# Splitting weights up to two units beyond each place, in place of one, in a two-block float32 transformer kernel

**Profile.** The page is one execution under the profiler, slowest core; times in us unless marked ns, Lnnn a source line. Parts: engine busy times, 40 slices in busy tenths (PEclk is TensorE's granted clock), DMA queues, the critical chain, the costliest instruction groups (busy, mean ns, idle before and its releaser), DMA issues.

```text
span 2979.4 us, 37367 instructions
## 1 busy us (share of the span) xinstructions
PE 2955.5 (99%) x13294; PEld 2429.6 (82%) x13294; DVE 2013.4 (68%) x2103; ACT 1730.2 (58%) x2453; POOL 493.1 (17%) x422
## 2 busy tenths in 40 slices
PE   9999999999999999999999999999999999999998
PEld 7887888888888888888877778888888888888887
DVE  6667654566667777676779996655566666666666
ACT  6776645547655555555665666554557555555555
POOL 1000110110034243320247660110000000000000
PEclk9999999999999999999999999999999999999999
DMA  7656666656666666666756555666666666666664
GB/s 244 183 156 179 202 193 203 199 183 200 194 192 220 194 219 192 222 220 196 253 183 199 178 184 180 209 207 211 204 203 186 199 196 191 194 192 193 194 190 162
DMA packets 298828, 588.43 MB, mean 198 GB/s; under 512 B 18448, under 2 KB 18464, under 8 KB 298336
## 3 DMA queue, kind: packets, MB, share of 16 engines
q1 hardware_dynamic: 292336, 563.61, 61.2%
q0 software_dynamic: 5952, 22.77, 2.4%
q10 hardware_dynamic: 432, 0.62, 0.1%
HBM read 574.35 MB, written 12.58 MB: 197 GB/s over the span
## 4 chain that ended last, share of the span: by engine, by line
PE 92%; DVE 4%; issue 1%; ACT 1%; DMA 1%; POOL 0%; SPq 0%; DVEq 0%; ACTq 0%
PE banks L1691 92%; DVE wlo L1095 2%; DMA raw<-in_w_in 1%; ACT whi L602 1%; DVE W L1488 0%; DVE W L1480 0%; PE banks L1694 0%; DVE banks L1481 0%; DVE banks L1483 0%; ACT L602 0%; ACT W L602 0%; ACT G L602 0%; DVE W L1348 0%; POOL W L508 0%; SPq L387 0%
## 5 line engine op out<-in xcount | busy, mean ns | idle before, releaser
L1095 DVE TENSOR_TENSOR wlo<-raw,whi 128x1024 fp32r<-128x1024 f32 x1048 | 1393.7, 1335 | 884.9 <-ACT whi L602 878.1
L602 ACT ACTIVATE whi<-raw 128x1024 fp32r<-128x1024 f32 x1048 | 1107.2, 1060 | 1052.9 <-PE banks L1691 939.7
L1691 PE MATMUL banks<-whi,Y 128*128 128x512 f32 x4800 | 1484.6, 389 | 0.3 <-DVE W L1176 0.2
L1691 PEld LDWEIGHTS banks<-whi,Y 128*128 128x128 f32 x4800 | 901.1, 188 | 188.2 <-issue 0.9
L1691 PE MATMUL banks<-wlo,Y 128*128 128x512 f32 x2400 | 933.7, 389 | 0.0
L1691 PE MATMUL banks<-whi,XH 128*128 128x512 f32 x1792 | 708.7, 395 | 14.5 <-DVE wlo L1095 14.5
L1691 PE MATMUL banks<-whi,XL 128*128 128x512 f32 x1792 | 699.6, 390 | 0.0
L1691 PE MATMUL banks<-wlo,XH 128*128 128x512 f32 x1792 | 699.5, 390 | 0.0
L1691 PEld LDWEIGHTS banks<-wlo,Y 128*128 128x128 f32 x2400 | 450.6, 188 | 93.1
L1691 PEld LDWEIGHTS banks<-whi,XH 128*128 128x128 f32 x1792 | 337.3, 188 | 96.8 <-issue 15.3
L1691 PEld LDWEIGHTS banks<-whi,XL 128*128 128x128 f32 x1792 | 337.2, 188 | 72.0
(11 more groups left out here) (252 smaller groups left out, 1220.0 us busy)
## 6 DMA issues: line engine op xcount, KB each, us to landing
raw<-in_w_in SPq DMA_DIRECT2D x384, 512.0 KB, 4.0
raw<-in_w_mlp_up SPq DMA_DIRECT2D x128, 512.0 KB, 4.0
raw<-in_w_mlp_down SPq DMA_DIRECT2D x128, 512.0 KB, 3.7
raw<-in_w_mlp_in SPq DMA_DIRECT2D x128, 512.0 KB, 3.8
raw<-in_w_mlp_out SPq DMA_DIRECT2D x128, 512.0 KB, 3.7
raw<-in_w_branch SPq DMA_DIRECT2D x80, 512.0 KB, 4.3
raw<-in_w_out SPq DMA_DIRECT2D x64, 512.0 KB, 4.4
tables<-G POOLq DMA_DIRECT2D x8, 1024.0 KB, 8.3
```

The source lines that it names most:

```text
L602: return nc.scalar.activation(out_, in_, f, **kw)
L1095: tt(wlo[:, i % RING, :], raw[:, i % RING, :], whi[:, i % RING, :].bitcast(F32), ALU.subtract)\
L1691: return nc.tensor.matmul(out_, l, r, start=start, stop=stop, **kw)
```

**Old kernel.**

| | before |
|---|---|
| median of 3 runs | 2980.73 us (2979.28 to 2980.91) |
| profiled execution, its span | 2979.4 us |
| TensorE busy | 2955.5 us (99%) |
| VectorE busy | 2013.4 us (68%) |
| ScalarE busy | 1730.2 us (58%) |
| GpSimd busy | 493.1 us (17%) |
| low parts (line 1095), 1048 of them | 1393.7 us, mean 1335 ns |
| high parts (line 602, `whi`), 1048 of them | 1107.2 us, mean 1060 ns |
| mean DMA rate | 198 GB/s |

**Computes.**

```python
def first_block(x, ...):
    xn = rms_norm(x, norm_mix_g[l])
    proj = xn @ w_in[l]
    ...
    branches = jnp.einsum('bskw,kwd->bskd', ys, w_branch[l])
    gates = jax.nn.sigmoid(gate_logits.reshape(b, s, N_BRANCH, d))
    merged = jnp.sum(gates * branches, axis=2)
    x = x + merged @ w_out[l]
    h = rms_norm(x, norm_mlp_g[l]) @ w_mlp_up[l]
    x = x + jnp.square(jax.nn.relu(h)) @ w_mlp_down[l]
    return x

def second_block(x, ...):
    proj = rmsnorm(x, norm1_g[l]) @ w_in[l]
    ...
    merged = jnp.sum(gates * br, axis=2)
    x = x + merged @ w_out[l]
    x = x + jnp.square(jax.nn.relu(rmsnorm(x, norm2_g[l]) @ w_mlp_in[l])) @ w_mlp_out[l]
    return rmsnorm(x, final_g)
```

**Change tried.** In the three loops over the places of a block (two on ScalarE, one on VectorE), the splits are brought up to the place and one more unit beyond it before the side steps. The first eight places of the first block, and those before them, keep the old depth, and a cap keeps the splits from running into the units of the MLP loop.

```diff
@@ ScalarE
                 for p_ in range(-1 if bi_ == 0 else -8, u0[b, "m"] - u0[b, "a"] - 32):
-                    hi_upto(u0[b, "a"] + p_ + 1)
+                    hi_upto(u0[b, "a"] + p_ + (1 if b == blocks[0] and p_ < 8 else 2))
                     for g in gens:
                         g.upto(p_)
                 boundary = [Steps(x_moves(b)), Steps(x_hi(b, "m")), Steps(norm(b, "m"))]
                 for p_ in range(u0[b, "m"] - u0[b, "a"] - 32, u0[b, "m"] - u0[b, "a"] + 8):
-                    hi_upto(u0[b, "a"] + p_ + 1)
+                    hi_upto(min(u0[b, "a"] + p_ + 2, u0[b, "m"] + 8))
                     for g in gens:
                         g.upto(p_)
                     for g in boundary:
@@ VectorE
                 for p_ in range(-1 if b == blocks[0] else -8, u0[b, "m"] - u0[b, "a"] + 8):
-                    lo_upto(u0[b, "a"] + p_ + 1)
+                    lo_upto(min(u0[b, "a"] + p_ + (1 if b == blocks[0] and p_ < 8 else 2), u0[b, "m"] + 8))
                     for g in gens:
                         g.upto(p_)
                     for g in boundary:
```

**Outcome.** The edit cost 1.4% of the run time.

The changed kernel takes 3020.66 us (4 runs, 3019.69 to 3023.07) against 2980.82 us for the kernel before (4 runs): a ratio of 1.0137, 95% interval 1.0125 to 1.0148. It is 40 us slower. The forecast was 2984 us with a range up to 2991 us.

The account below looks back on a forecast made before the run. The prediction took TensorE to bound the kernel, busy for 2955.5 of 2979.4 us. It summed 2980.7 - 5 (recovered waits) + 9 (delayed steps) to about 2984 us, range 2976 to 2991.

Parts of the forecast that it names:

- by a unit: At side steps that directly followed TensorE's freeing of a ring slot: one more split ahead delays them 2.72 us.
- three places: First gates' sigmoids, down-projection adds at the turn to block 2, fourth output add before each MLP: delay makes TensorE wait.
- The gain in this stretch: State-space stretch of block 2: about half of 6.0 us of TensorE's waits for weight splits would be recovered.
- The delays that were priced: Later side steps at three places, plus possible bank waits at the last down projections: 9 us of cost in the sum.
- the first product bank: First gates: four sigmoids come a unit later, so TensorE waits some 2.7 us more for this bank.
- the fourth output add before each MLP: Before each MLP: this add is delayed like the down-projection add, costing about 1 us, twice.
- the turn to block 2: Down-projection add starts about 2.4 us later, costing 1.3 us; three like it about 0.6 us each: 3.1 us.
- accumulator banks: Last down projections: bank waits may add 1 us.
- gain in block 1: Late side step holding back the next unit: most of a 2.4 us TensorE wait would be recovered.
- its 3.7 us: TensorE's waits for weight splits near 200 to 330 us, part of 14.5 us in all.
- The other side: Delayed steps keep slack, split waits outside the start vanish: 8 to 9 us faster, about 2972 us; faster by over 0.2%: 0.09.

**Why the prediction was wrong.**

**The main cause.** The kernel became 40 us slower, and 36 us of it come from the queue of loads in block 2. The loads are issued in program order, and in every five places there are two state-space table loads, which wait for GpSimd to finish an old state. Splitting two units ahead makes ScalarE and VectorE ask, before the attention steps of a place, for the weight unit whose load stands right behind the first of these (the even one). Moving the table loads one place later, with the depth of two kept, gave 2984.29 us in place of 3020.66 us; moving only the even ones gave 2984.55 us, and only the odd ones 3024.34 us. Moving them one place earlier in the old kernel, with its depth of one, gave 3014.89 us. ScalarE's waits for raw weights between 1500 and 1870 us were 47.0 us before, 113.2 us in the changed kernel and 48.7 us with the table loads later.

**It is a loop through four engines.** With ScalarE alone two ahead, the kernel took 2991.71 us, and the table loads waited 155.6 us, as before. With VectorE two ahead as well they waited 218.6 us. The state-space step then stands behind one more low part, and behind a late one where the load is held up. Counted from TensorE's start on the unit of the place, the even-numbered states are ready after 9.4 us on average, in place of 5.1 us, and so the next table load holds the weights up for longer. VectorE's order is not the only way into this: in the old kernel with the table loads one place earlier they waited 219.4 us.

**The step that failed.** The prediction said that a delayed side step is held back "by a unit", 2.72 us, because ScalarE waits for TensorE to free a ring slot, and that three places can't bear this. That took the raw unit as always landed. In the state-space stretch it is not: the old kernel's ScalarE already waited for raw units 20 times there, 47.0 us in all (28 times and 113.2 us in the changed kernel), and the old queue of loads waited 155.9 us for states. These waits did little harm (6.0 us of TensorE's waits in this stretch), because ScalarE came to such a unit only after the attention step of the place before it. The prediction never asked where in the queue of loads the newly wanted unit stands.

**The gain in this stretch fell with it.** The prediction took half of the 6.0 us of waits for low parts in block 2's mixers as a gain. In the changed kernel the waits of TensorE there sum to 32.0 us (14.8 + 8.6 + 3.5 + 2.3 + 1.6 + 1.2), 26 us more. The granted clock fell too, to 0.97, 0.96 and 0.99 in the three 100 us from 1600 us on, where it was 1.00; an estimate from these means is 3 + 4 + 1 = 8 us. Together that is 34 of the 36 us. The Trainium skill, on the page "TensorE: Matmul & The Clock Gate", section "What's actually happening", says that the clock is binary, 1.2 or 2.4 GHz, and drops after idling; the means under 1.00 beside long waits agree with it.

**The delays that were priced.** Their sizes were nearly right. A wait of 2.7 us was expected for the first product bank, after the four sigmoids of the gates; it measured 2.9 us. About 1 us was expected twice for the fourth output add before each MLP; the two measured 1.9 us together. For the turn to block 2, 3.1 us of waits before transposes and 1 us for accumulator banks were expected; the trace has 1.8 us and 1.1 us, and 1.2 us without a releaser.

**Whose order makes these delays.** The prediction put the first of them on ScalarE, whose sigmoids come a unit later. With ScalarE alone two ahead they come as late, and TensorE does not wait for any of the three: neither for the first product bank, nor for the output adds, nor at the turn. The MLP loop of block 1 then starts 7.4 us earlier than in the old kernel, in place of 3.0 us. It takes VectorE's second unit ahead as well: its low part needs a split that ScalarE makes only after the four sigmoids, and the first gate product stands behind it and starts at 313.70 us, in place of 308.31 us. So here the size was right and the path only in part.

**Luck in the forecast for the rest.** The forecast for all but the queue, 2984 us, is what the kernel took with the table loads one place later (2984.29 us), and with the old depth kept in block 2's mixers (2984.38 us). Part of that agreement is luck. The gain of about 3 us that was expected in the mixers did not come in the first of these runs (TensorE's waits there are 7.0 us, 6.0 us before), and the gain in block 1 was larger by more than that.

**The gain in block 1 was larger.** About 2.4 us was expected, and TensorE stood 7.0 us ahead at the last gate before the products. The wait of 2.4 us for a late low part is gone, and with it two shorter ones of 1.0 and 0.3 us between 200 and 236 us, which the prediction had in its 3.7 us but did not count as a gain. TensorE's busy time from 40 to 250 us rose by as much, from 208.66 to 210.00 us. About 1.7 us came from the clock, which the last section shows. Some 1.5 us of the 7.0 us stay unexplained.

**The other side.** The prediction named faster as the strongest other outcome, and gave slower by over 0.2% a chance of 0.28. The side that came true was not the likely one, and its size (40 us, where the range allowed 10) lay outside of the range.

**What to carry to other kernels.**

Before running further ahead on a shared ring, write down for each place which load brings the newly wanted piece, and what stands ahead of it in the same queue; a load that waits on computed data turns every load behind it into a dependent of that computation. Put such a conditional load behind all pieces that are wanted before the steps which release it. Waits that cost nothing in the old profile (here 47.0 us of ScalarE for weights and 155.9 us of the queue for states) are the places to look, since a reorder of one unit can move them ahead of a critical step. Choose the depth for each engine by itself, too: here ScalarE one more unit ahead brought 7.4 us up to the first MLP, and VectorE's one more unit gave 4.4 us of it back. ScalarE alone ahead, with the old depth in block 2's mixers, was not run.

**What the runs showed of the hardware that was not expected.**

A wait of TensorE of 2.4 us cost more than itself. In the kernel before, the granted clock and TensorE's busy time around the wait that ended at 259.3 us (windows as above):

```profile
256.00:260.00 4.00, 1.60 (x7) 1.01 (x7) 1.78 (x3) 4.00 (x5) 0.00 (x0) 1.00 0.04 16
260.00:264.00 4.00, 4.00 (x14) 3.22 (x13) 4.00 (x7) 1.77 (x2) 0.00 (x0) 0.57 0.77 220
```

The mean granted clock of the 4 us after the wait was 0.57, so most of them ran at the lower of the two levels, 1.2 GHz, and about 4.00 x (1 - 0.57) = 1.7 us of work were lost in addition (an estimate from this row). In the changed kernel the wait is gone and the clock is 1.00 there:

```profile
260.00:264.00 4.00, 4.00 (x19) 3.31 (x18) 3.35 (x5) 3.98 (x5) 0.00 (x0) 1.00 0.85 252
```

Not every wait of this length does that. In the changed kernel the wait of 2.93 us for the first product bank ends at 315.04 us, and the clock stays at 1.00 (the same columns):

```profile
312.00:316.00 4.00, 1.07 (x5) 0.83 (x5) 3.53 (x4) 2.30 (x3) 0.00 (x0) 1.00 0.29 60
316.00:320.00 4.00, 4.00 (x20) 3.28 (x19) 3.20 (x5) 1.06 (x1) 1.46 (x1) 1.00 0.88 251
```

What makes the difference between the two, the runs do not show.
